# First pair's selection built from positions alone, its row numbers signalled first, its products begun behind two turned groups

### Which function is being tuned?

```python
def reference(x, ...):
    h = x
    h = h + hybrid_mixer(rmsnorm(h, norm1_g[0]), ...)
    h = h + hier_moe(rmsnorm(h, norm2_g[0]), router_g, ..., w_gate, w_up, w_down)
    return rmsnorm(h, final_g)

def hier_moe(xn, ...):
    # group of experts by the largest group logit, then the top 2 of its 8 experts
    expert_id, weight = ...
    # tokens sorted by expert; each expert's tokens pass through its gated MLP
    h = jax.nn.silu(xblk @ w_gate[e]) * (xblk @ w_up[e])
    y = h @ w_down[e]
    # and are summed back into their tokens with their weights
    return jax.ops.segment_sum(y * w, tok, num_segments=n)
```

### Which lines change?

- `select_first` builds the first pair's comparison from `pos` and from the load of expert 0 as soon as the positions are there. It does not read `order` or the shared expert's number. It stands ahead of the ranking.
- TensorE turns this selection before it computes the order of the pairs, and finishes `further_units` ahead of the turned rows. The ranking's small results move to bank 5 of PSUM, since banks 6 and 7 now hold the selection.
- `take_selection` writes the row numbers (`idx`) first of its six operations, not last, with a semaphore of their own (`idx_ready`), on which the gather waits. This holds for all units.
- For the first pair, products begin when the first of the groups of rows is in `xg`; groups 0 and 1 are turned ahead of them, groups 2 and 3 behind the first group of products. The second pair's selection is turned behind two groups of products instead of one.

```diff
--- before.py
+++ after.py
@@ -236,6 +236,7 @@
             sem(n) for n in ("used", "silu_done", "h_done", "htr_done", "ht_ready"))
         yh_done, y_split, cb_done, add_done, moe_done = (
             sem(n) for n in ("yh_done", "y_split", "cb_done", "add_done", "moe_done"))
+        idx_ready = sem("idx_ready")
         out_ready = sem("out_ready")
         dve_step = sem("dve_step")
         stored = sem("stored")
@@ -367,7 +368,7 @@
             def gather(u):
-                pool.wait_ge(selt_done, u + 1)
+                pool.wait_ge(idx_ready, u + 1)
                 if not isinstance(u, int) or u > 0:
                     pool.wait_ge(gat_done, u * (KT // 4))
                 pool.sem_inc(gather_free, 1)
@@ -721,11 +722,13 @@
                                      start=(b == 0), stop=(b == n))
             nc.tensor.matmul(ps[:, 5, 0:1], m128[:].rearrange("p e t -> p (e t)"), ones[:, 0:1], start=True, stop=True)
-            nc.tensor.matmul(ps[:, 6, 0:E], ones, msumb[:], start=True, stop=True).then_inc(rank_done, 1)
-
-            pe.wait_ge(order_ready, 1)
-            nc.tensor.matmul(ps[:, 7, 0:E], cand_e, unit_ofb[:], start=True, stop=True)
-            nc.tensor.matmul(ps[:, 7, E:2 * E], ones, full_ofb[:], start=True, stop=True).then_inc(order_done, 1)
+            nc.tensor.matmul(ps[:, 5, 64:64 + E], ones, msumb[:], start=True, stop=True).then_inc(rank_done, 1)
+
+            def order_pairs():
+
+                pe.wait_ge(order_ready, 1)
+                nc.tensor.matmul(ps[:, 5, 128:128 + E], cand_e, unit_ofb[:], start=True, stop=True)
+                nc.tensor.matmul(ps[:, 5, 128 + E:128 + 2 * E], ones, full_ofb[:], start=True, stop=True).then_inc(order_done, 1)
             def further_units():
@@ -831,8 +834,12 @@
                 p, more = u % 2, u + 1 < PAIRS
                 s = pe.value_load(shared_b[0:1, u:u + 1], min_val=0, max_val=1)
                 for l in range(2 * KX):
+                    if u == 0 and l == 1:
+                        turn_rows(0, 2, KT // 4)
+                    if l % 2 == 0:
+                        pe.wait_ge(xg_done, u * (KT // 4) + l // 2 + 3)
                     gate_up(u, p, l, s)
-                    if more and l == 0:
+                    if more and l == (1 if u == 0 else 0):
                         pe.wait_ge(add_done, u * (DX * NT) + NT)
                         turn_selection(u + 1)
                     if more and 3 <= l < 3 + KT // 4 - 1:
@@ -842,11 +849,11 @@
                 turn_hidden(u)
                 back(u, p, u + 2 if more else u + 1, s)
+            turn_selection(0)
+            order_pairs()
+            further_units()
+            turn_rows(0, 0, 2)
             pe.wait_ge(pairs_ready, 1)
-            turn_selection(0)
-            further_units()
-            turn_rows(0)
-            pe.wait_ge(xg_done, KT // 4 + 2)
             for u in range(PAIRS):
                 pair_unit(u)
             n_over = pe.value_load(over_n[0:1, 0:1], min_val=0, max_val=MAX_OVER - 1)
@@ -1132,8 +1139,59 @@
             link(nc.vector.tensor_scalar(pos[:], pos[:], -1.0, None, ALU.add))
+            def select():
+
+                nc.vector.tensor_tensor(self_[:].rearrange("p n (h c) -> p n h c", h=4),
+                                        iota_c[:, 0:TILE].unsqueeze(1).unsqueeze(1).to_broadcast([P, NT, 4, TILE]),
+                                        pc[:].unsqueeze(3).to_broadcast([P, NT, 4, TILE]), ALU.is_equal).then_inc(sel_ready, 1)
+
+            def select_pair(u):
+
+                first, second = (dve.value_load(order[0:1, u * 2 + ab:u * 2 + ab + 1], min_val=0, max_val=E - 1)
+                                 for ab in range(2))
+                shared = dve.value_load(shared_e[0:1, u:u + 1], min_val=0, max_val=E - 1)
+                nc.vector.tensor_scalar(pc[:, :, 0:1], pos[:, :, bass.ds(shared, 1)], shared_r[:, u:u + 1], None, ALU.subtract)
+                nc.vector.tensor_copy(pc[:, :, 1:2], pos[:, :, bass.ds(second, 1)])
+                nc.vector.tensor_copy(pc[:, :, 2:3], pos[:, :, bass.ds(first, 1)])
+                nc.vector.tensor_scalar(pc[:, :, 3:4], pos[:, :, bass.ds(first, 1)], -float(TILE), None, ALU.add)
+                for k, e in enumerate((shared, second, first)):
+                    last = nc.vector.tensor_copy(wc[:, :, k:k + 1], w32[:, :, bass.ds(e, 1)])
+                link(last)
+                select()
+
+            def take_selection(u, p):
+
+                dve.wait_ge(seltr_done, u + 1)
+                if not isinstance(u, int) or u > 0:
+                    dve.wait_ge(rows_in, u * 16)
+                nc.vector.tensor_scalar(idx[:], ps[:, 7, 3:4], float(NO_ROW), None, ALU.add).then_inc(idx_ready, 1)
+                nc.vector.tensor_copy(selt[p][:].rearrange("p n t -> p (n t)"), ps[:, 6])
+                nc.vector.tensor_copy(wsl[0:TILE, p:p + 1], ps[0:TILE, 7, 0:1])
+                nc.vector.tensor_copy(wsl[TILE:CAP, p:p + 1], ps[TILE:CAP, 7, 1:2])
+                nc.vector.tensor_copy(rsl[:, p:p + 1], ps[:, 7, 4:5])
+                nc.vector.tensor_copy(wsl[CAP:, p:p + 1], ps[CAP:, 7, 2:3]).then_inc(selt_done, 1)
+
+            def select_first():
+
+                first, second = pos[:, :, 0:1], pos[:, :, 1:2]
+                nc.vector.tensor_scalar(own_flag[:], ps[:, 5, 64:65], float(CAP), None, ALU.is_gt)
+                nc.vector.tensor_tensor(gsum[:], first, second, ALU.subtract)
+                nc.vector.tensor_tensor(gw[:], w32[:, :, 0:1], w32[:, :, 1:2], ALU.subtract)
+                nc.vector.tensor_copy(pc[:, :, 1:2], second)
+                nc.vector.tensor_copy(pc[:, :, 2:3], first)
+                nc.vector.tensor_scalar(pc[:, :, 3:4], first, -float(TILE), None, ALU.add)
+                nc.vector.tensor_copy(wc[:, :, 1:2], w32[:, :, 1:2])
+                link(nc.vector.tensor_copy(wc[:, :, 2:3], w32[:, :, 0:1]))
+                link(nc.vector.tensor_scalar(gsum[:], gsum[:], -float(TILE), own_flag[:], ALU.add, ALU.mult))
+                nc.vector.scalar_tensor_tensor(out=pc[:, :, 0:1], in0=second, scalar=-float(TILE), in1=gsum[:], op0=ALU.add, op1=ALU.add)
+                link(nc.vector.scalar_tensor_tensor(out=wc[:, :, 0:1], in0=gw[:], scalar=own_flag[:], in1=w32[:, :, 1:2],
+                                                    op0=ALU.mult, op1=ALU.add))
+                select()
+
+            select_first()
+
             nc.vector.scalar_tensor_tensor(out=key[:], in0=ps[:, 5, 0:1], scalar=float(E), in1=key_col, op0=ALU.mult, op1=ALU.add)
-            link(nc.vector.scalar_tensor_tensor(out=keys[:], in0=ps[:, 6, 0:E], scalar=float(E), in1=key_row,
+            link(nc.vector.scalar_tensor_tensor(out=keys[:], in0=ps[:, 5, 64:64 + E], scalar=float(E), in1=key_row,
                                                 op0=ALU.mult, op1=ALU.add))
             link(nc.vector.tensor_scalar(ahead[:], keys[:], key[:], None, ALU.is_gt))
             link(nc.vector.tensor_reduce(rank[:], ahead[:], AX, ALU.add))
@@ -1146,10 +1204,11 @@
             nc.vector.tensor_copy(unit_ofb[:], unit_of[:])
             link(nc.vector.tensor_scalar(own_flag[:], ps[:, 5, 0:1], float(CAP), None, ALU.is_gt))
             nc.vector.tensor_scalar(full_ofb[:], unit_of[:], own_flag[:], None, ALU.mult).then_inc(order_ready, 1)
+            take_selection(0, 0)
             dve.wait_ge(order_done, 1)
-            nc.vector.tensor_scalar(orderf[:].rearrange("p u b -> p (u b)"), ps[:, 7, 0:E], 1.0 / PER, None, ALU.mult)
-            link(nc.vector.tensor_scalar(flags[:].unsqueeze(2), ps[:, 7, E:2 * E].rearrange("p (u b) -> p u b", b=2)[:, :, 0:1],
+            nc.vector.tensor_scalar(orderf[:].rearrange("p u b -> p (u b)"), ps[:, 5, 128:128 + E], 1.0 / PER, None, ALU.mult)
+            link(nc.vector.tensor_scalar(flags[:].unsqueeze(2), ps[:, 5, 128 + E:128 + 2 * E].rearrange("p (u b) -> p u b", b=2)[:, :, 0:1],
                                          1.0 / PER, None, ALU.mult))
             nc.vector.tensor_copy(order[:], orderf[0:1].rearrange("p u b -> p (u b)"))
             nc.vector.tensor_scalar(shared_r[:], flags[:], float(TILE), float(TILE), ALU.mult, ALU.add)
@@ -1161,43 +1220,6 @@
             nc.vector.tensor_copy(shared_e[:], sharedf[0:1]).then_inc(pairs_ready, 1)
             dve.wait_ge(pairs_ready, 1)
...
-                if u == 0:
-                    first, second = 0, 1
...
-            select_pair(0)
-            take_selection(0, 0)
             select_pair(1)
             link(nc.vector.tensor_tensor(by_unit[:].rearrange("p (u b) -> p u b", b=2),
```

More of the change, by code:

```diff
@@ L1162, in _ @@
             dve.wait_ge(pairs_ready, 1)
-            def select():
-                nc.vector.tensor_tensor(self_[:].rearrange("p n (h c) -> p n h c", h=4),
-                                        iota_c[:, 0:TILE].unsqueeze(1).unsqueeze(1).to_broadcast([P, NT, 4, TILE]),
-                                        pc[:].unsqueeze(3).to_broadcast([P, NT, 4, TILE]), ALU.is_equal).then_inc(sel_ready, 1)
```

(11 more changed lines are left out.)

### What does the profiler show before the change?

One profiled execution on the slowest core, in us unless ns is written; L12 is line 12 of the kernel. 1 busy time (PEld: TensorE's weight loads), 2 busy tenths in 40 slices (PEclk: granted clock), 3 DMA queues, 4 the chain that ended last, 5 costly groups with the idle time before them and its releaser, 6 DMA issues.

```text
span 2262.6 us, 31240 instructions
## 1 busy us (share of the span) xinstructions
PE 2088.9 (92%) x12506; PEld 1355.2 (60%) x12506; DVE 491.4 (22%) x902; ACT 404.7 (18%) x512; POOL 525.0 (23%) x231
## 2 busy tenths in 40 slices
PE   6999999999999999999996899999998889899985
PEld 5878788878888888887885333333333333333342
DVE  4042103210000000032113122222222212222224
ACT  4222122222222222221222100000000000000002
POOL 2444444334444444443431000000000000000000
PEclk8999999999999999999998999999999999999998
DMA  5323332223333333335344799999999999999994
GB/s 210 96 90 98 90 100 93 84 84 95 101 93 101 93 95 100 93 93 210 121 136 190 310 418 419 418 419 418 415 415 412 416 413 409 417 408 418 417 418 195
DMA packets 94166, 544.33 MB, mean 241 GB/s; under 512 B 11632, under 2 KB 12656, under 8 KB 41968
## 3 DMA queue, kind: packets, MB, share of 16 engines
q1 hardware_dynamic: 89568, 531.67, 61.0%
q0 software_dynamic: 2304, 8.39, 1.0%
q10 hardware_dynamic: 2192, 2.75, 0.4%
HBM read 542.77 MB, written 8.39 MB: 244 GB/s over the span
## 4 chain that ended last, share of the span: by engine, by line
PE 36%; issue 32%; DMA 15%; POOL 15%; DVE 1%; SPq 0%; ACT 0%; POOLq 0%; DVEq 0%
PE ps L749 20%; DMA ring_a<-in_expert_w_dram 15%; POOL wl L365 15%; PE ps L818 3%; PE ps L819 3%; PE ps L615 2%; PE ps L617 2%; PE ps L616 2%; PE ps L684 1%; PE ps L771 1%; PE ps L769 0%; PE ps L761 0%; SPq L275 0%; DVE h L1298 0%; PE ps L676 0%
## 5 line engine op out<-in xcount | busy, mean ns | idle before, releaser
L365 POOL TENSOR_TENSOR wl<-raw,wh 128x1024 fp32r<-128x1024 f32 x208 | 504.6, 2426 | 679.7 <-ACT wh L435 504.5
L603 PE MATMUL ps<-xh,wh 128*128 128x512 f32 x1024 | 400.2, 391 | 11.7 <-ACT sg L472 5.7
L604 PE MATMUL ps<-xl,wh 128*128 128x512 f32 x1024 | 399.5, 390 | 0.0
L605 PE MATMUL ps<-xh,wl 128*128 128x512 f32 x1024 | 399.4, 390 | 0.0
L749 PE MATMUL ps<-ring_a,xg 128*32 128x512 f32 (+1 forms) x3072 | 346.0, 596 | 29.6 <-DMA ring_a<-in_expert_w_dram 27.5
L435 ACT ACTIVATE wh<-raw 128x1024 fp32r<-128x1024 f32 x160 | 169.8, 1061 | 677.3 <-PE ps L605 677.3
L749 PEld LDWEIGHTS ps<-ring_a,xg 128*32 128x32 f32 x3072 | 118.7, 110 | 225.5 <-issue 221.4
L603 PEld LDWEIGHTS ps<-xh,wh 128*128 128x128 f32 x1024 | 192.9, 188 | 53.0 <-issue 12.0
L374 POOL DMA_INDIRECT xgn<-rows,idx x16 | 16.0, 999 | 892.7 <-DVE idx L1197 867.3
L605 PEld LDWEIGHTS ps<-xh,wl 128*128 128x128 f32 x1024 | 192.9, 188 | 40.3
L604 PEld LDWEIGHTS ps<-xl,wh 128*128 128x128 f32 x1024 | 192.9, 188 | 40.0
(11 more groups left out here) (223 smaller groups left out, 1790.5 us busy)
## 6 DMA issues: line engine op xcount, KB each, us to landing
ring_a<-in_expert_w_dram SPq DMA_DIRECT2D x256, 1024.0 KB, 23.2
ring_b<-in_expert_w_dram SPq DMA_DIRECT2D x128, 1024.0 KB, 23.8
raw<-in_mixer_w_dram SPq DMA_DIRECT2D x208, 512.0 KB, 3.6
xnat<-in_x_dram SPq DMA_DIRECT2D x4, 1024.0 KB, 11.4
h<-in_x_dram SPq DMA_DIRECT2D x4, 1024.0 KB, 6.6
out_dram<-h SPq DMA_DIRECT2D x4, 1024.0 KB, 4.0
rows<-hg SPq DMA_DIRECT2D x3, 1024.0 KB, 7.5
g1bc<-in_norm_g_dram SPq DMA_DIRECT2D x1, 1024.0 KB, 8.0
```

What stands on the lines that cost most here:

```text
L365: nc.gpsimd.tensor_tensor(wl[:, s], raw[:, c], wh[:, s].bitcast(F32), ALU.subtract).then_inc(lo_done, 1)
L603: nc.tensor.matmul(o, whi, ah[:, k], start=(k == 0), stop=False)
L604: nc.tensor.matmul(o, whi, al[:, k], start=False, stop=False)
L605: last = nc.tensor.matmul(o, wlo, ah[:, k], start=False, stop=(k == kts - 1))
```

### How fast was the old version?

| | before |
| --- | --- |
| median of 3 runs | 2269.13 us |
| the profiled execution's own time | 2264.31 us |
| its span | 2262.6 us |
| TensorE busy | 2088.9 us (92%) |
| VectorE busy | 491.4 us (22%) |
| expert chunks into ring_a and ring_b | 384 of 1024 KB |
| GpSimd gathers of rows | 16, 5.6 to 11.2 us to landing, median 9.6 |

### What did the forecast say?

The prediction took the stream of expert weights to bound the kernel from the first pair on. Its terms, 4.1 + 2.2 - 1.0 = 5.3 us, came off 2269.1 to give 2263.8 us, range 2261.0 to 2267.0.

### What happened to the run time?

Change in run time: -0.19%.

The changed kernel took 2264.45 us (median of 17 runs, 2261.63 to 2267.27) against 2267.37 us for the kernel before on the same chips (17 runs). The ratio is 0.9981 with a 95% interval of 0.9975 to 0.9988: by this ratio faster by about 4.3 us, and the interval holds 2.7 to 5.7 us. The two medians themselves lie 2.9 us apart.

What follows compares the result with a forecast made beforehand.

Steps and rivals of the forecast that it cites:

- most weight just outside: Whole kernel: faster by over 0.2% (under 2264.6 us) given 0.61, within 0.2% given 0.35, slower given 0.04.
- turning of the first pair's rows starts earlier: First pair on TensorE: turning starts near 1245.3 us instead of 1249.4, a gain of 4.1 us.
- products follow the turning sooner: First pair: two turned groups instead of four ahead of the products remove about 2.2 us.
- first group of products at half clock: First products on TensorE: part runs at half clock, charged 1 us, between 0.3 and 1.7.
- That the end moves with the first group, as long as TensorE keeps ahead of the stream: First pair onward: whatever moves the first product group's end, 1258.2 us, moves the kernel's end if TensorE keeps ahead.
- The selection's time: First pair's selection: comparison starts near 1233.3 us instead of 1237.8; row numbers are read near 1236.8 instead of 1242.4.
- The gather among the opening chunks: First pair's gather: issued near 1237.9 us, overlaps the opening fill, rows at 1244 to 1246; 5.57 us alone before.
- That the table, not the rows, starts the turning: Before first turning: TensorE first finishes the table of further units, placed at 1245.2 us; turning starts near 1245.3.
- Two turned groups fewer, less the clock: First pair: two fewer groups turned ahead gain about 2.2 us, less 1 us for products at half clock.
- The rival, a stream that idles because groups at half clock fall behind: First four or so groups: half clock, 7.5 us each; stream idles about 10 us, end near 2274; slower given 0.04.

### Why the prediction held in its range, with one step wrong and two terms mis-sized

The forecast was 2263.8 us, a gain of 5.3; the ratio puts the gain at 4.3 us (2.7 to 5.7), which lies just inside 0.2% of the kernel's time where the forecast put most weight just outside. That the time itself, 2264.45 us, came within 0.7 us of the forecast is in part luck: the forecast was counted from 2269.1 us, and the kernel before took 2267.37 in the comparison, so the medians give a gain of only 2.9 us. The terms of the forecast, beside the same terms read from one profiled execution of each kernel:

| term, us gained | forecast | measured |
| --- | --- | --- |
| turning of the first pair's rows starts earlier | 4.1 | 2.65 |
| products follow the turning sooner | 2.2 | 3.1 |
| first group of products at half clock | -1.0 (-0.3 to -1.7) | -1.65 |
| wait for the second pair's rows | no term | -1.8 |
| sum | 5.3 | 2.3 |

**Main cause.** From the first pair on, the stream of expert weights at some 418 GB/s sets the pace, and each further chunk waits for a group of products. The kernel is faster because the first group of products ends sooner: from the end of the positions to the first further chunk it took 26.6 us before and 22.5 after. From that chunk to the end it took 1004.2 us before and 1006.0 after, so 1.8 us of the 4.1 were given back. With the early selection but all four groups turned first, the first stretch took 23.2 us and the kernel was at 0.9973 of before; with the order of turning, the products' wait and the later second selection alone, the kernel was at 1.0000. So the early selection is the gain, together with a looser wait (the products wait for the first of the four groups of rows and no longer for all four). The reordered turning, with the later second selection that came with it, is not.

- **That the end moves with the first group, as long as TensorE keeps ahead of the stream.** The first part held; the condition did not. This is the step of the forecast that failed. The second pair's selection is turned a group later, its gather was issued 6.9 us behind the first further chunk instead of 3.5, and under the full stream it took 9.9 us to land (8.9 before). TensorE then waited 4.11 us where it had waited 0.89, the group behind the wait ran at half clock (5.59 us instead of 3.64), slots came free late, and the stream had a hole of 2.3 us. With those rows turned one group later the hole was gone and the kernel took 2262.16 us, 0.9968 of before. The diff has the line on the second selection; the forecast gave it no price.
- **The selection's time.** Forecast: comparison 1.5 us and row numbers 5.0 us behind the start of the last operation on the positions, from which all such figures here are counted. Measured: 1.57 and 4.97.
- **The gather among the opening chunks.** Forecast: rows land 12 to 14 us behind the positions. Measured: issued after 6.19 and landed 7.2 us later, 13.4 together; alone it had been 5.57 us. The Trainium skill says in "DMA: Bandwidth & Descriptors", section "Queues, rings and completion order", that a DMA engine takes turns between the queues that have work for it. The traces agree in that a gather of rows takes longer the more of the stream it meets: 5.4 to 5.6 us alone, 6.8 to 7.4 with the end of the opening fill, 9.5 to 9.8 in the median of each kernel's 16 gathers, of which all but the first run under the full stream.
- **That the table, not the rows, starts the turning.** Right, with its size wrong: forecast 13.5 us behind the positions and a gain of 4.1 us, measured 14.97 and 2.65. VectorE sat 2.29 us ahead of the second pair's selection in the register loads that pick its experts, and the table is made behind that selection; the forecast had no term for it. Before, the first pair's selection had one such load and idled 1.03 us; the second's had three and idled only 0.69 us, as they ran behind other work. With the turning put inside the table's construction it started after 13.65 us.
- **Two turned groups fewer, less the clock.** Forecast 2.2 - 1.0 = 1.2 us; measured 3.1 - 1.65 = 1.5 us for the reordered turning and the looser wait together. The granted clock was still 0.50, that is 1.2 GHz, over 1255 to 1256 us and 0.79 over the next one, and the first group, from 1252.83, took 5.40 us; with throwaway work that kept the clock at 1.00 (2.4 GHz) it took 3.73. The charge was too small but within the span it was given, 0.3 to 1.7 us. Of the 1.5 us only 0.7 belong to the two groups themselves: the looser wait, which the forecast did not tell apart from them, gave the other 0.8 without moving any turn.
- **The rival, a stream that idles because groups at half clock fall behind.** It was priced at 10 us over the first four groups and did not come in that form: of these only the first was slow. Its mechanism, a stream that outruns TensorE, is the one that came, in its smaller size of 2 us and by a wait for rows.

In sum: 2.65 + 1.5 = 4.1 us at the start, 1.8 us given back, so 2.3 us between the two profiled executions. The medians of the 17 runs each say 2.9 us, their ratio 4.3 us with a lower bound of 2.7. The difference is not explained. It is not chance of this one kernel: for the four other variants that were run seven times or more, the ratio likewise gives 1.0 to 2.8 us more than the parts do. All of them are held against the same single profiled execution of the kernel before, so that execution may have been short in these parts; this was not tested. One execution of the kernel before differs from another by up to 8 us.

### What carries over to other kernels?

Where a stream of weights sets the pace, price the start by the first slot that comes free, and then go on reading: the next wait of the engine that frees the slots must be over before the stream has refilled what was freed. Moving a request later to clear the path of the first item is a loan on the second, and a gather asked for under a full stream took 9.6 us here in the median instead of 5.6. When an early start seems to need a new order of work, try the looser wait first: here it gave 0.8 of the 1.5 us of that half of the change, and the kernel that had it without the reordering lost nothing behind it (1003.8 us from the first further chunk to the end, 1004.2 before).

### What did the runs show of the hardware that was not expected?

- The first group of 32 products after the idle stretch took 3.73, 3.75, 4.10, 4.29, 5.17, 5.40, 5.41 and 5.69 us over eight kernels, according to when the granted clock went from 0.50 to 1.00: it was 1.00 all through the groups of 3.73 and 3.75 us, rose about 1.0 us into the one of 4.10 and 4.2 us into the one of 5.69 (worked out from stretches of 1 us). Three of them (5.17, 5.40, 5.41) had the same turning and products there. The Trainium skill says in "TensorE: Matmul & The Clock Gate", section "Part 1: The HAM clock gate (the "warmup" mystery)", that the number of slow matmuls at the start varies from run to run of the same kernel; these three rows fit that.
- A wait of 4.1 us in the middle of the products was enough for the granted clock to fall to 0.50 again: the group behind it took 5.59 us instead of 3.64.
- 28 throwaway turns (5.9 us of work) lifted the clock to 1.00 and bought nothing, as it was back at 0.50 from 1248 us on, before the turning at 1249.27 and the products at 1251.17; 53 turns spread up to the turning kept it at 1.00 over 1245 to 1250 us.
